# Second expert layer of a routed transformer block: one pair of expert tiles in six multiplied with seven products in place of eight

### What does this kernel compute?

```python
def block(xb):
    ...
    idx = jnp.take_along_axis(cand_i.reshape(t, PEER_HEADS, K * K), best_pos, axis=-1)
    gate = jax.nn.softmax(best_s, axis=-1).astype(xb.dtype)
    h = jax.nn.gelu(jnp.einsum('thkd,td->thk', u_table[idx], xb), approximate=False)
    return jnp.einsum('thk,thkd->td', gate * h, v_table[idx])
...
x = _layer_norm(DN_ALPHA * x + _peer(x, peer_w_q[l], peer_sub_keys[l], peer_u[l], peer_v[l]),
                ln2_g[l], ln2_b[l])
```

### Which lines change?

Of the 128 tiles, 10 pairs are taken out, each behind 10 plain tiles (4 plain tiles stand ahead and 4 behind). A pair is a product of 256 experts by 1024 outputs for 256 tokens, in 2 x 2 blocks of each operand; it is done with seven block products (21 matmuls) in place of eight (24). GpSimd makes four sums of 128x128 blocks of the activations after the sixth activation split of a round, and the rests of blocks and sums, 128x512 each, after the eighth. VectorE makes four sums of weight blocks, then the rests of the plain weight blocks, then those of the sums; ScalarE makes the tops. Four products go to banks of their own that stay open over all pairs, and are added at the end by VectorE. Later waits on loads count the three `expert_begun` steps of a pair, the third of which stands for the next plain tile.

```diff
...
+        HEAD, LAST, SINGLES = 4, 4, 10
+        V_ROUNDS = (NKEY - HEAD - LAST) // (SINGLES + 2)
+        assert HEAD + LAST + V_ROUNDS * (SINGLES + 2) == NKEY
...
+        A11, A21, A12, A22, S1, S3, S2, S4 = range(8)
+        T1, T3, T2, T4 = range(4)
...
             four = [V.take(pe) for _ in range(4)]
-            def v_tile(g, j):
-                static = isinstance(g, int)
-                first_tile, last_tile = static and g == 0, static and g == NKEY - 1
-                slot, b = mixed.n % E_SLOTS, mixed.n % 2
+            def v_tile(slot, first_tile=False, begins=True):
+                b = slot % 2
                 mixed.n += 1
                 pe.wait_ge(v_split, mixed.at(mixed.n))
                 pe.wait_ge(h_split, mixed.at(mixed.n))
@@ -2937,24 +2962,78 @@
                         outs = slice(n * 512, (n + 1) * 512)
                         first, last = three_passes(pe, four[2 * t + n][:, :], (h_top[:, b, tokens], h_rest[:, b, tokens]),
                                                    (expert_top[:, slot, outs], expert_rest[:, slot, outs]),
-                                                   first_tile, last_tile)
-                        if t == n == 0:
+                                                   first_tile, False)
+                        if t == n == 0 and begins:
                             first.then_inc(expert_begun, 1)
-                        if last_tile:
-                            last.then_inc(V.done, 1)
-            for g in range(4):
-                v_tile(g, g)
-            loop(pe, NKEY - 8, 4, lambda g, j: v_tile(None, j), [(mixed, 4)])
-            for g in range(NKEY - 4, NKEY - 2):
-                v_tile(g, g)
+            pairs = Count()
+            def v_pair(p1, p5, p7, p6, first_pair, last_pair):
+                def product(bank, a, top, rest, own=True):
+                    at = slice(a * P, (a + 1) * P)
+                    return three_passes(pe, bank[:, :], (a_top[:, at], a_rest[:, at]), (top, rest),
+                                        first_pair and own, last_pair and own)
+                def raw(i, n):
+                    outs = slice(n * 512, (n + 1) * 512)
+                    return expert_top[:, 2 + i, outs], expert_rest[:, 2 + i, outs]
+                def summed(i):
+                    at = slice(i * 512, (i + 1) * 512)
+                    return t_top[:, at], t_rest[:, at]
+                pe.wait_ge(a_split, of_pair(pairs, 2, 1))
+                pe.wait_ge(raw_split, of_pair(pairs, 2, 1))
+                first, last = product(p1, A11, *raw(0, 0))
+                first.then_inc(expert_begun, 1)
+                if last_pair:
+                    last.then_inc(A.done, 1)
+                pe.wait_ge(raw_split, of_pair(pairs, 2, 2))
+                first, _ = product(four[0], A12, *raw(1, 0), own=False)
+                first.then_inc(expert_begun, 1)
+                pe.wait_ge(a_split, of_pair(pairs, 2, 2))
+                _, last = product(four[1], S4, *raw(1, 1), own=False)
+                last.then_inc(raw_used, 1)
+                pe.wait_ge(t_split, of_pair(pairs, 2, 1))
+                first, last = product(p5, S1, *summed(T1))
+                first.then_inc(expert_begun, 1)
+                if last_pair:
+                    last.then_inc(A.done, 1)
+                _, last = product(p7, S3, *summed(T3))
+                if last_pair:
+                    last.then_inc(A.done, 1)
+                pe.wait_ge(t_split, of_pair(pairs, 2, 2))
+                _, last = product(p6, S2, *summed(T2))
+                if last_pair:
+                    last.then_inc(A.done, 1)
+                _, last = product(four[2], A22, *summed(T4), own=False)
+                last.then_inc(t_used, 1)
+                pairs.n += 1
+            for g in range(HEAD + SINGLES):
+                v_tile(g % E_SLOTS, first_tile=(g == 0))
+            seen["sums"] = A.filled.n
+            of_sums = [A.take(pe) for _ in range(4)]
+            v_pair(*of_sums, True, False)
+            def v_round(last_pair=False):
+                for i in range(SINGLES):
+                    v_tile(i % E_SLOTS, begins=(i > 0))
+                v_pair(*of_sums, False, last_pair)
+            loop(pe, V_ROUNDS - 2, 1, lambda g, j: v_round(), [(mixed, SINGLES), (pairs, 1)])
+            v_round(last_pair=True)
...
-            loop(act, NKEY - 3, 4, lambda g, j: top_expert(), [(tops, 4)])
+            while tops.n < NKEY + HEAD:
+                top_expert()
+            pairs = Count()
+            def round_act(g):
+                for _ in range(8):
+                    top_expert()
+                act.wait_ge(s_sum, of_pair(pairs, 4, 4))
+                if pairs.n:
+                    act.wait_ge(t_used, of_pair(pairs, 1, 0))
+                nc.scalar.copy(a_top[:, 0:512], pair_block(g)).then_inc(a_top_ready, 1)
+                nc.scalar.copy(a_top[:, 512:1024], s_plain).then_inc(a_top_ready, 1)
+                for _ in range(8, SINGLES):
+                    top_expert()
+                n = tops.n
+                tops.n += 2
+                for slot in (2, 3):
+                    full = 16 * (n // E_SLOTS + 1)
+                    act.wait_ge(expert_landed[slot], full if tops.term is None else tops.term * (16 // E_SLOTS) + full)
+                act.wait_ge(expert_begun, tops.at(n - 2))
+                nc.scalar.copy(expert_top[:, 2, 0:512], expert_w[:, 2, 0:512]).then_inc(raw_top_ready, 1)
+                nc.scalar.copy(expert_top[:, 3, :], expert_w[:, 3, :]).then_inc(raw_top_ready, 1)
+                for i in range(2):
+                    at = slice(i * 1024, (i + 1) * 1024)
+                    act.wait_ge(t_sum, of_pair(pairs, 3, 1 + 2 * i))
+                    nc.scalar.copy(t_top[:, at], t_plain[:, at]).then_inc(t_top_ready, 1)
+                pairs.n += 1
+            round_act(HEAD + SINGLES)
+            loop(act, V_ROUNDS - 1, 1, lambda g, j: round_act(g * 12 + (HEAD + 2 * SINGLES + 2)), [(tops, 12), (pairs, 1)])
+            top_expert()
+            top_expert()
+            act.wait_ge(raw_used, V_ROUNDS)
+            top_expert()
+            top_expert()
+            act.wait_ge(A.done, seen["sums"] + 1)
...
-            loop(dve, NKEY - 2, 4, v_rests, [(mixed, 4)])
+            pairs, landings = Count(), Count()
+            def round_dve():
+                for i in range(SINGLES):
+                    v_rests(i % E_SLOTS)
+                full = 16 * ((NKEY + HEAD + SINGLES) // E_SLOTS + 1)
+                for slot in (2, 3):
+                    dve.wait_ge(expert_landed[slot], of_pair(pairs, 48, full))
+                if pairs.n:
+                    dve.wait_ge(t_split, of_pair(pairs, 2, 0))
+                b11, b12, b21, b22 = [expert_w[:, 2 + i, n * 512:(n + 1) * 512] for i in range(2) for n in range(2)]
+                halves_of = [t_plain[:, i * 512:(i + 1) * 512] for i in range(4)]
+                vec.tensor_tensor(t_plain[:, 0:1024].rearrange("p (i n) -> p i n", i=2), expert_w[:, 2:4, 512:1024],
+                                  expert_w[:, 2, :].rearrange("p (i n) -> p i n", i=2), ALU.subtract).then_inc(t_sum, 1)
+                dve.wait_ge(t_sum, of_pair(pairs, 3, 1))
+                vec.tensor_tensor(halves_of[T2], b22, halves_of[T1], ALU.subtract).then_inc(t_sum, 1)
+                dve.wait_ge(t_sum, of_pair(pairs, 3, 2))
+                vec.tensor_tensor(halves_of[T4], b21, halves_of[T2], ALU.subtract).then_inc(t_sum, 1)
+                dve.wait_ge(t_sum, of_pair(pairs, 3, 3))
+                dve.wait_ge(raw_top_ready, of_pair(pairs, 2, 1))
+                vec.tensor_tensor(expert_rest[:, 2, 0:512], b11, expert_top[:, 2, 0:512].bitcast(F32), ALU.subtract
+                                  ).then_inc(raw_split, 1)
+                dve.wait_ge(raw_top_ready, of_pair(pairs, 2, 2))
+                vec.tensor_tensor(expert_rest[:, 3, :], expert_w[:, 3, :], expert_top[:, 3, :].bitcast(F32), ALU.subtract
+                                  ).then_inc(raw_split, 1)
+                for i in range(2):
+                    at = slice(i * 1024, (i + 1) * 1024)
+                    dve.wait_ge(t_top_ready, of_pair(pairs, 2, 1 + i))
+                    vec.tensor_tensor(t_rest[:, at], t_plain[:, at], t_top[:, at].bitcast(F32), ALU.subtract
+                                      ).then_inc(t_split, 1)
+                pairs.n += 1
...
+            dve.wait_ge(bank_copied, 1)
+            dve.wait_ge(A.done, seen["sums"] + 4)
+            vec.tensor_tensor(u2, u1, p6, ALU.add).then_inc(sums_added, 1)
+            with_residual(0, 0, u1)
+            dve.wait_ge(sums_added, 1)
+            vec.tensor_tensor(u4, u2, p5, ALU.add).then_inc(sums_added, 1)
+            vec.tensor_tensor(u3, u2, p7, ALU.add).then_inc(sums_added, 1)
+            dve.wait_ge(sums_added, 2)
+            with_residual(0, 1, u4)
+            dve.wait_ge(sums_added, 3)
+            with_residual(1, 0, u3)
```

(117 more changed lines are left out.)

### What did one profiled run look like?

One profiled execution on the slowest core, in us unless ns is written; L12 is line 12 of the kernel. 1 busy time (PEld: TensorE's weight loads), 2 busy tenths in 40 slices (PEclk: granted clock), 3 DMA queues, 4 the chain that ended last, 5 costly groups with the idle time before them and its releaser, 6 DMA issues.

```text
span 1733.6 us, 32733 instructions
## 1 busy us (share of the span) xinstructions
PE 1682.9 (97%) x12718; PEld 1498.6 (86%) x12718; DVE 1149.4 (66%) x1883; ACT 789.3 (46%) x1239; POOL 358.1 (21%) x325
## 2 busy tenths in 40 slices
PE   6999999999999999999899999999999999999997
PEld 2999769877999889878779999999999988888886
DVE  4877777687565466874664799488999644444444
ACT  4433345755454444642244534555544433333334
POOL 2000010111000010000010667500000155555554
PEclk9999999999999999999999999999999999999999
DMA  9878855436564544430044455555555566666665
GB/s 359 291 270 299 294 216 171 146 122 245 181 215 172 194 137 144 171 122 27 27 171 151 132 173 181 164 160 162 158 157 163 171 194 193 193 192 192 192 192 166
DMA packets 64960, 314.40 MB, mean 181 GB/s; under 512 B 7216, under 2 KB 7632, under 8 KB 45776
## 3 DMA queue, kind: packets, MB, share of 16 engines
q1 hardware_dynamic: 63504, 305.94, 53.3%
q10 hardware_dynamic: 1280, 6.82, 1.1%
q0 software_dynamic: 64, 0.04, 0.0%
HBM read 311.72 MB, written 1.05 MB: 180 GB/s over the span
## 4 chain that ended last, share of the span: by engine, by line
PE 89%; DVE 5%; DMA 3%; ACT 2%; issue 1%; POOL 1%; SPq 0%; DVEq 0%; POOLq 0%; ACTq 0%
PE bank L421 25%; PE bank L423 24%; PE bank L422 24%; DMA ring<-in_stream 2%; DVE ring_rounded L381 2%; PE bank L2900 2%; PE bank L2873 1%; PE bank L2459 1%; DMA ring<-in_experts 1%; PE bank L1442 1%; POOL ring_rounded L3206 1%; PE bank L853 1%; PE bank L2472 1%; ACT arena_rounded L367 1%; PE bank L2112 1%
## 5 line engine op out<-in xcount | busy, mean ns | idle before, releaser
L423 PE MATMUL bank<-yb_rounded,ring_rounded 128*128 128x256 f32 x2032 | 574.3, 283 | 0.0
L2991 ACT CAST ring_rounded<-ring 128x1024 fp32r<-128x1024 f32 x248 | 260.4, 1050 | 284.6 <-DMA ring<-in_experts 284.6
L423 PEld LDWEIGHTS bank<-yb_rounded,ring_rounded 128*128 128x128 f32 x2032 | 389.2, 192 | 0.0
L381 DVE TENSOR_TENSOR ring_rounded<-ring,arena_rounded 128x1024 fp32r<-128x1024 f32 x230 | 270.9, 1221 | 117.1 <-ACT arena_rounded L367 116.5
L421 PE MATMUL bank<-yb_rounded,arena_rounded 128*128 128x256 f32 x1104 | 315.3, 286 | 2.6 <-DVE ring_rounded L381 1.7
L422 PE MATMUL bank<-yT_rounded,arena_rounded 128*128 128x256 f32 x1104 | 312.4, 283 | 0.0
L3166 DVE TENSOR_TENSOR ring_rounded<-ring,ring_rounded 128x1024 fp32r<-128x1024 f32 x128 | 156.8, 1225 | 191.7 <-ACT ring_rounded L2991 191.7
L421 PE MATMUL bank<-yb_rounded,ring_rounded 128*128 128x256 f32 x960 | 278.0, 290 | 1.3 <-ACT field L3018 0.5
L367 ACT CAST arena_rounded<-ring 128x1024 fp32r<-128x1024 f32 x230 | 229.1, 1048 | 95.0 <-PE bank L421 88.3
L422 PE MATMUL bank<-yT_rounded,ring_rounded 128*128 128x256 f32 x960 | 271.1, 282 | 0.0
L422 PE MATMUL bank<-ring_rounded,arena_rounded 128*128 128x512 f32 x688 | 267.8, 389 | 0.0
(11 more groups left out here) (447 smaller groups left out, 2621.6 us busy)
## 6 DMA issues: line engine op xcount, KB each, us to landing
ring<-in_stream SPq DMA_DIRECT2D x140, 1024.0 KB, 4.9
ring<-in_experts SPq DMA_DIRECT2D x256, 512.0 KB, 3.6
field<-in_stream SPq DMA_DIRECT2D x28, 512.0 KB, 7.1
field<-in_stream SPq DMA_DIRECT2D x4, 1024.0 KB, 7.0
yT<-in_stream SPq DMA_DIRECT2D x4, 512.0 KB, 7.7
field<-in_gains ACTq DMA_DIRECT2D x3, 512.0 KB, 8.6
field<-in_gains ACTq DMA_DIRECT2D x1, 1536.0 KB, 6.6
const<-in_const SPq DMA_DIRECT2D x1, 1473.0 KB, 11.7
```

Of the source, the lines that this page charges most:

```text
L381: ins = nc.vector.tensor_tensor(ring_r[:, g % SLOTS, half], ring[:, g % SLOTS, half], top.bitcast(F32), ALU.subtract)
L423: return first, pe.matmul(bank, s_rest, m_top, start=False, stop=stop)
L2991: nc.scalar.copy(expert_top[:, n % E_SLOTS, :], expert_w[:, n % E_SLOTS, :]).then_inc(expert_top_ready, 1)
```

### How long did it take before?

| what | value |
|---|---|
| time of the profiled execution | 1735.36 us |
| its span | 1733.6 us |
| TensorE (PE) busy over the span | 97% |
| VectorE (DVE) busy | 66% |
| ScalarE (ACT) busy | 46% |
| GpSimd (POOL) busy | 21% |
| mean granted TensorE clock | 0.997 |
| 1400 to 1700 us: PE / DVE / ACT / POOL busy | 300.0 / 134.8 / 115.6 / 170.8 us |
| 1400 to 1700 us: DMA share, granted clock | 0.63, 1.00 |

### What did the forecast say?

The prediction took TensorE to bound the layer, with feeders hardly running ahead. Ten pairs at 0.7 + 1.6 + 2.8 - 0.7 = 4.4 us cost 44 us, final additions about 1: 1779 us, range 1757 to 1793.

### What happened to the run time?

The kernel now needs 4.7% more time.

The changed kernel takes 1817.47 us (median of 5 runs, 1816.12 to 1819.09) against 1735.45 us for the kernel before beside it: a ratio of 1.0473, 95% interval 1.0459 to 1.0487. It is slower by 82 us, in the forecast direction and by nearly twice the forecast 44.

What follows compares the result with a forecast made beforehand.

Steps and rivals of the forecast that it cites:

- What a pair saves: On TensorE, a pair drops 3 of 24 matmuls at 0.227 us each: 0.68 us, or 6.8 us for ten pairs.
- GpSimd late: TensorE waits for GpSimd's splits in each pair: about 0.7 us behind four sums, about 1.6 us behind two rests.
- VectorE late ahead of a pair: TensorE starts each pair some 2.2 us late, then waits 0.5 us more for VectorE's second raw split.
- The clock stays: TensorE's clock was expected to stay as before, so no time was added for it.
- The end: The additions at the end of the layer were to add about 1 us.
- Sum: Per pair, 0.7 and 1.6 us for GpSimd plus 2.8 for VectorE, less 0.7 saved: 4.4 us, ten times 44.

### Why was the prediction right in direction and wrong in size?

The kernel with one pair in six multiplied by seven products takes 1817.5 us against 1735.5; the forecast was 1779, range 1757 to 1793. **The cause of the loss is that the engines which feed TensorE finish too late for it, and that each lateness costs more than its own work**: GpSimd's because it collides with VectorE, VectorE's because TensorE's clock falls behind it. Of the 82 us, 38 are gaps at waits for GpSimd, 26.5 gaps ahead of the pairs for VectorE, and 17.8 matmuls at the lower clock behind those. Two steps of the forecast failed: the size of GpSimd's lateness, and the clock that was to stay.

- **What a pair saves** was forecast as 3 matmuls at 0.227 us, 0.68 us a pair and 6.8 in all, from the distance between matmul starts and not from their shown length of 0.39 us. The spacing held. With neither the collisions nor VectorE's work for the pairs, the layer's matmuls took 348.6 us against 350.1 before, small waits eating most of the 6.8. That kernel as a whole took 1734.9 us, ratio 0.9994: the later end took the rest.
- **GpSimd late: right in kind, too small by 40%.** The forecast priced four sums and two rests by their widths and came to 2.3 us of waiting per pair. The widths were right (sum 0.46 us against 0.43, rest 1.29 against 1.36), but the waits were 3.96 us of gaps per pair: 1.86 behind the sums where 0.7 was forecast, 1.87 behind the rests where 1.6 was, and short ones. This is the first step that failed: durations of GpSimd taken as if VectorE were idle. A two-input subtraction on VectorE that is already running stretches GpSimd's from 0.46 to 1.44 us, and from 0.74 to 1.49. With VectorE's rests for plain tiles cut to 8 columns and all of GpSimd's work in place, the kernel took 1776.6 us, as with GpSimd's extra work left out (1777.0). The gaps at GpSimd's splits fell from 39.6 us to 3.5; the rest of the 41 us won is mostly that the clock fell behind eight pair waits and not ten. So the extra work and the collisions make the 40 us of gaps together: take away either, and nearly all of them go. Without collisions the extra work costs 0.33 us per pair, and behind the sums nothing. The forecast had 1.6 us behind the rests without any collision, so that it came near the measured 1.87 is in part luck. (The short rests also free the plain splits, whose casts had a mean of 0.81 us in the kernel before and 0.42 us then, so part of the 40 us is room that the extra work could have used; the two parts were not separated.) The Trainium skill, "SBUF — State Buffer", section "Who interferes with whom", says that a VectorE instruction with two SBUF inputs contends with a GpSimd instruction that reads SBUF, that the port pair they share is an exclusive lock, and that the order of issue decides which of them is blocked. The traces agree: in the kernel before, all 126 casts of GpSimd from 1376 us to the end of this layer began while VectorE's subtraction ran and ended 0.25 to 0.26 us after it, and in the changed kernel the rests that began ahead of one took no more than 1.30 us.
- **VectorE late ahead of a pair: right.** The forecast said 2.2 us before the first split and 0.5 before the second. The reason given was that the pair's second tile lands 1.2 us ahead of it and that VectorE then has four operations to do, the last of them the first split. Measured: gaps of 2.58 to 2.71 us before the first in the ten pairs, about 0.3 before the second. The timeline shows VectorE starting at 1538.27, when the tile has landed, and finishing the first split at 1541.86; TensorE starts at 1542.01.

```profile
1538.27 1.33 DVE L3318 TENSOR_TENSOR const<-ring 128x1024 f32<-128x1024 f32 x1 [5.20 <-DMA ring<-in_experts]
...
1541.17 0.69 DVE L3326 TENSOR_TENSOR ring_rounded<-ring,ring_rounded 128x512 fp32r<-128x512 f32 x1
...
1542.01 0.47 PE L421 MATMUL bank<-ring_rounded,arena_rounded 128*128 128x512 f32 x1 [2.49 <-DVE ring_rounded L3326]
```

- **The clock stays: wrong.** The forecast said so in as many words. This is the second step that failed, a term put at nothing. Behind each of these ten waits the granted clock is 0.50 for about 3 us (1.2 GHz of 2.4), and 8 to 10 matmuls cost 0.2 us more each: 17.8 us. With VectorE's work for the pairs left out (1781.6 us) these stretches vanish in all rounds but the first, which still has it. With GpSimd's extra work left out (1777.0 us) they stay behind seven of the ten waits, and with VectorE's plain rests made short (1776.6 us) behind eight. So they need the wait for VectorE, but that wait alone does not bring one every time; whether GpSimd's waits or the longer round that goes with them brings the others is open. With 11 filler matmuls in TensorE's wait the pairs run at 1.00 and the kernel takes 1808.6 us, faster by 9 us with 110 matmuls more. The Trainium skill, "TensorE: Matmul & The Clock Gate", section "HAM oscillation — how this bites in real kernels", describes a loop in which a wait in each pass lowers the clock, and the next block of matmuls starts slow. It tells it of longer waits than these. The trace of the changed kernel agrees with it for all ten pairs, at gaps of 2.65 us.
- **The end** was forecast 1 us longer for the additions, and is 1.3 us longer in the changed kernel (9.07 to 10.42 us from the last matmul); where TensorE is fed in time it is 3.1 us longer.
- **Sum.** Forecast per pair 0.7 + 1.6 + 2.8 - 0.7 = 4.4 us. Measured: 3.8 for GpSimd (beyond the one wait that the kernel had before), 2.65 for VectorE, 1.8 for the clock, 0.65 for restarts and small gaps, less 0.68: 8.2 us. The two missing pieces, GpSimd's larger waits (1.5 us) and the clock (1.8 us), are nearly all of the difference.

### What carries over to other kernels?

Before work is taken off a busy engine by giving more to its feeders, read how far ahead they are at one tile: here the pitch was 2.72 us and GpSimd ready only some 0.4 us early, so lumps of 2 to 3 us of extra work on it outweighed a saving of 0.7 us. Price an operation on GpSimd by whether a two-input operation of VectorE is running when it begins, not by its width alone. And count a wait of TensorE of 2.65 us, repeated every round, as the wait plus the slow matmuls behind it, here two thirds more where each wait was followed by them.

### What did the runs show of the hardware that was not expected?

- GpSimd's 128x256 cast and subtraction take 0.40 and 0.74 us alone. When they begin while a 128x1024 subtraction of VectorE runs, they take up to 1.47 and 1.63 in the changed kernel. In the kernel before, each of the 126 casts from 1376 us on ended 0.25 to 0.26 us after such a subtraction. The mean cast was 0.81 us in the kernel before and 0.42 us once VectorE's rests were short.
- The clock fell behind every idle time of 2.65 us ahead of a pair in the changed kernel and behind none of its 20 waits for GpSimd with gaps of 1.7 to 1.95 us; yet with the pairs' waits filled it fell behind three waits for GpSimd with gaps of 1.96 to 2.05 us. With GpSimd's extra work left out, it fell behind seven of ten waits of about 2.65 us. The length of one wait alone does not tell it.
- A restart costs something at the full clock too: behind a wait the second matmul starts 0.31 us after the first, not 0.227.
